# Layer 3 of a four-layer kernel: the low half of a weight block is made by VectorE one block later

**Trace summary.** The page is one execution under the profiler, slowest core; times in us unless marked ns, Lnnn a source line. Parts: engine busy times, 40 slices in busy tenths (PEclk is TensorE's granted clock), DMA queues, the critical chain, the costliest instruction groups (busy, mean ns, idle before and its releaser), DMA issues.

```text
span 2381.0 us, 36140 instructions
## 1 busy us (share of the span) xinstructions
PE 2312.4 (97%) x14230; PEld 1894.7 (80%) x14230; DVE 1349.6 (57%) x2393; ACT 1077.6 (45%) x2066; POOL 33.5 (1%) x40
## 2 busy tenths in 40 slices
PE   8999999999889999999999999999999999999999
PEld 6658878778857999777667788888888887798888
DVE  5454432333646767577886434534434778756776
ACT  4343422223545555545556423522323765655543
POOL 0300000000100000000000000000000000000000
PEclk9999999999999999999999999999999999999999
DMA  8473333333365555255554322222222222154554
GB/s 312 169 272 110 98 115 124 115 126 105 107 230 178 195 177 179 92 197 191 196 207 151 106 97 84 85 98 98 97 95 92 89 89 72 58 164 151 188 184 151
DMA packets 95319, 335.97 MB, mean 141 GB/s; under 512 B 10672, under 2 KB 12720, under 8 KB 95024
## 3 DMA queue, kind: packets, MB, share of 16 engines
q1 hardware_dynamic: 95152, 333.67, 41.3%
HBM read 332.58 MB, written 1.05 MB: 140 GB/s over the span
## 4 chain that ended last, share of the span: by engine, by line
PE 85%; DVE 6%; ACT 5%; issue 2%; DMA 2%; SPq 0%; ACTq 0%; DVEq 0%
PE out L1443 19%; PE out L1444 19%; PE out L1445 19%; PE out L1437 7%; PE out L1441 3%; PE sc L1516 2%; DVE w_lo L1852 2%; DMA raw<-stream 2%; PE pt L1525 1%; PE out L1381 1%; PE pv L1543 1%; ACT w_hi L1582 1%; PE pv L1541 1%; PE pt L1381 1%; PE aux L1341 1%
## 5 line engine op out<-in xcount | busy, mean ns | idle before, releaser
L1443 PE MATMUL out<-act,w_lo 128*128 128x512 f32 (+1 forms) x1816 | 650.3, 358 | 8.8 <-DVE w_lo L1852 3.1
L1582 ACT CAST w_hi<-raw 128x1024 fp32r<-128x1024 f32 (+2 forms) x444 | 453.0, 1023 | 411.5 <-PE out L1445 337.5
L1444 PE MATMUL out<-act,w_hi 128*128 128x512 f32 (+1 forms) x1816 | 637.5, 351 | 0.0
L1445 PE MATMUL out<-act,w_hi 128*128 128x512 f32 (+1 forms) x1816 | 637.1, 351 | 0.0
L1852 DVE TENSOR_TENSOR w_lo<-raw,w_hi 128x1024 fp32r<-128x1024 f32 (+2 forms) x444 | 528.4, 1193 | 126.6 <-ACT w_hi L1582 126.4
L1443 PEld LDWEIGHTS out<-act,w_lo 128*128 128x128 f32 x1816 | 345.5, 190 | 65.3 <-issue 13.3
L1445 PEld LDWEIGHTS out<-act,w_hi 128*128 128x128 f32 x1816 | 345.3, 190 | 45.5
L1444 PEld LDWEIGHTS out<-act,w_hi 128*128 128x128 f32 x1816 | 345.7, 190 | 43.5
L1443 PE MATMUL out<-mix,w_lo 128*128 128x512 f32 (+1 forms) x734 | 261.2, 356 | 1.0 <-DVE mix L2157 1.0
L1444 PE MATMUL out<-mix,w_hi 128*128 128x512 f32 (+1 forms) x734 | 260.1, 354 | 0.0
L1445 PE MATMUL out<-mix,w_hi 128*128 128x512 f32 (+1 forms) x734 | 260.0, 354 | 0.0
(11 more groups left out here) (281 smaller groups left out, 2883.2 us busy)
## 6 DMA issues: line engine op xcount, KB each, us to landing
raw<-stream SPq DMA_DIRECT2D x604, 512.0 KB, 3.5
raw<-stream SPq DMA_DIRECT2D x16, 384.0 KB, 3.1
raw<-stream SPq DMA_DIRECT2D x16, 256.0 KB, 2.7
x<-xin SPq DMA_DIRECT2D x4, 512.0 KB, 5.7
consts<-const SPq DMA_DIRECT2D x1, 1344.0 KB, 8.2
x<-ctx SPq DMA_DIRECT2D x1, 1024.0 KB, 5.9
out<-x SPq DMA_DIRECT2D x8, 128.0 KB, 1.7
consts<-const SPq DMA_DIRECT2D x1, 320.0 KB, 5.6
```

Source lines behind the costliest of these rows:

```text
L1443: nc.tensor.matmul(ps, wl, xh, start=(k == 0), stop=False)
L1444: nc.tensor.matmul(ps, wh, xl, start=False, stop=False)
L1445: ins = nc.tensor.matmul(ps, wh, xh, start=False, stop=(k == s.nk - 1))
L1582: nc.scalar.copy(w_hi[:, number % HL, 0:n], raw[:, place[number] % RAW, 0:n]).then_inc(S["hi_ready"], 1)
```

**Starting point.**

| | before |
|---|---|
| median of 3 runs | 2384.16 us |
| span of the profiled execution | 2381.0 us |
| TensorE (PE) busy, whole span | 2312.4 us, 97% |
| VectorE (DVE) busy | 1349.6 us, 57% |
| ScalarE (ACT) busy | 1077.6 us, 45% |
| L1852, all `w_lo` | 444 instructions, 528.4 us busy |
| L1582, all `w_hi` | 444 instructions, 453.0 us busy |
| mean granted clock of TensorE | 0.992 |

**Task.**

```python
pc = hc @ w_in[i]            # context: conv, q, k, v, gates
px = hx @ w_in[i]            # latent, the same
keys = jnp.concatenate([k_x, k_c], axis=1)
...
s = jnp.einsum('bqhcd,bkhcd->bhcqk', qi, keys) * scale
p = jax.nn.softmax(s, axis=-1)
w = p[:, :, 0] - lam * p[:, :, 1]
...
z = a * jax.nn.sigmoid(g)                      # GLU, then a depthwise convolution of 31 taps
return jax.nn.silu(layernorm(z, ln_g, ln_b))
...
y_conv = conformer_conv(...) @ w_conv_out
y_attn = attn @ w_attn_out
return (g_conv * y_conv + g_attn * y_attn) @ w_out
...
x = x + gx2 * sqrelu_mlp(modulate(rmsnorm(x, norm2_g[i]), sx2, ax2), w_mlp1[i], w_mlp2[i])
```

**Change tried.** On VectorE, `split_due` is called at each block that is not of the feed-forward part or a residual, before VectorE's other work on that block. It made the low half of the block three ahead at once in layers 1 and 3, and in layers 2 and 4, for the roles listed, it noted the block and made its low half at the next call, that is at the next block or at the next unit of the modulation, whichever comes first. Now layer 3 does as layers 2 and 4. The roles in layer 3 are queries and keys ("q"), values ("v"), the convolution's input ("glu"), the gates ("sig") and the products with the gates ("yconv", "yattn"). ScalarE's cast stays where it was, and so do the order of transfers and all of TensorE's work.

```diff
             due = []
 
             def split_due(s=None):
 
 
                 if due:
                     split_lo(due.pop())
                 if s is None:
                     return
-                if s.layer in (1, 3) and s.role in ("q", "v", "pool", "glu", "sig", "yconv", "yattn"):
+                if s.layer in (1, 2, 3) and s.role in ("q", "v", "pool", "glu", "sig", "yconv", "yattn"):
                     due.append(s.number + AHEAD)
                 else:
                     split_lo(s.number + AHEAD)
```

**Forecast.** The prediction took TensorE to set the pace, busy 362.3 of the 370 us from 930 to 1300 us. From 2384.2 us it took off 2.3 for shorter waits and added 1 for later transfers: about 2383 us, range 2376 to 2390.

**Effect.** Slower: a run takes 1.1% more time than it did.

The kernel with the change takes 2412.19 us (median of 4 runs, 2409.3 to 2415.34), beside 2385.78 us for the kernel before on the same chip: ratio 1.0114, 95% interval 1.0095 to 1.0132. It is slower by 1.1%, or 26.4 us. The prediction was 2383 us in a range of 2376 to 2390; the time lies outside.

What follows compares the result with a forecast made beforehand.

Steps and rivals of the forecast that it cites:

- TensorE waits for transfers for 1.5 us; I expect that to grow by about 1 us: Ring of raw weights: a later low half frees its slot later and delays a transfer, adding about 1 us of waits.
- taps of 746 ns: VectorE's order: the low half comes after the block's other work, often three or more convolution taps at 746 ns.
- TensorE should not come to wait for them themselves: Low halves are made up to three blocks ahead, a block being 24 matmuls, so TensorE should not wait for them.
- The clock: Matmul speed on TensorE from 930 to 1300 us: granted clock 1.00 already, and the change does not touch it.
- three waits named as the gain: TensorE's waits for probabilities (3.8 us), a convolution-output product (1.4) and ScalarE's copy (1.5): at most 6.7, about a third won.
- strongest way to the other side: Ring tighter than its waits tell: deferral by a few taps costs some 0.5 us at about 20 blocks, giving 2394 us.
- chance of 0.13 for slower: Whole kernel: the chance given to a time slower by over 0.3%; within 0.3% had 0.72.

**Why the prediction was wrong.**

The prediction was no change (2383 us, 2376 to 2390); the kernel takes 2412.2 us, 1.1% more than before.

**The main cause: slots of the raw ring are freed late.** VectorE's subtraction that makes a low half is also the last read of the block's slot in `raw`, and SyncE fills the slot again only then. In layer 3 the ring carries the units of the modulation too, up to four of them between two weight blocks, and it has four slots. A weight block is fetched three blocks before TensorE needs it, but a unit is read by TensorE as soon as its turn in the ring comes. Where four units lie between two weight blocks, the slot that a low half frees is refilled with the fourth of them, which TensorE reads before the next weight block. TensorE's waits for transfers went from 1.5 to 22.0 us. With every low half made as early as before and only the release of the slot delayed by a mark, the kernel takes 2410.3 us, ratio 1.0099 (1.0078 to 1.012): the whole loss, within the uncertainty, without VectorE's new order. (The 4.1 us that the new order wins and the 3.8 us that it loses elsewhere, both below, nearly cancel.)

**The step that failed: "TensorE waits for transfers for 1.5 us; I expect that to grow by about 1 us".** The term was mis-sized by a factor of 20: it grew by 20.5 us. The step took the wait of before as a measure of how tight the ring was. A small wait says only that transfers were seldom late, not by how much they were early. In the trace before, a weight load waited 0.27 us, until 1047.83 us, for a transfer that had been issued 3.34 us earlier (the median to landing in this stretch is 4.4 us). The margin was already nought there. With the low half of that slot made 3.75 us later, TensorE waited 3.94 us at the same place.

**The delay was also mis-sized: taps of 746 ns were counted, the rope was not.** Behind a block of values, VectorE's list has the rope of the keys before the next place where a due low half is made. The rope waits for TensorE to finish that block and to spread the norm (up to 3.51 us of idle time of VectorE in the kernel after). At the place with the 3.94 us wait, the low half started 3.20 us after the start of that spreading in place of 0.55 us ahead of it; that is the 3.75 us. With the 8 blocks of values alone deferred the kernel takes 2407.1 us (ratio 1.0086); with the 52 others alone 2393.1 us (1.0032). With the change and, besides, due low halves put ahead of the taps, three of the four long waits shrink from about 3.9 to about 2.5 us, so the taps were a part of the delay and the rope the rest. Yet that kernel still takes 2409.0 us (1.0109): TensorE's wait for the probabilities rises from 1.1 to 6.7 us, and its busy time is 10.1 us above that of the kernel before.

**"TensorE should not come to wait for them themselves", said of the low halves, failed once.** The last product before the output projection defers the low half of the third of three blocks that start together, behind its own multiply and add and two more subtractions: TensorE waits 4.0 us in place of 0.2. With only the gates and products of layer 3 deferred the kernel takes 2389.1 us (1.0017, interval 1.0008 to 1.0027); with that one low half made at once, 2382.8 us (1.0, 0.9986 to 1.0014).

**The clock was left out of the sum.** The prediction said that the change does not touch it. It does, through the waits: behind the 3.94 us wait scores take 2.08 us in place of 1.13, and matmuls of 512 columns 0.63 us in place of 0.39, until full speed returns. Windows of 40 us with a wait of 2.9 us or more have a mean granted clock of 0.91 to 0.96, and the same windows of the kernel before have 1.00. TensorE's busy time rose from 2312.4 to 2320.2 us, 7.8 us of the 28.0 us between the two spans. This agrees in kind with the Trainium skill, "TensorE: Matmul & The Clock Gate", Part 1, by which an idle TensorE drops to 1.2 GHz and a busy one runs at 2.4 GHz: the matmuls behind the wait of 4.02 us start 0.43 us apart, and at full speed 0.23 us apart. For back-to-back matmuls of 512 columns the same part of the Trainium skill gives 426.7 and 215.7 ns; the first fits, and the second is a little below the 0.23 us measured here, which is what counts for this kernel.

**What was right.** Two of the three waits named as the gain did shrink: that for the probabilities from 3.8 to 1.1 us and that for the product from 1.4 us to nothing, 4.1 us where 2.3 us were forecast. The third, for ScalarE's copy of the probabilities, stayed at 1.5 us. VectorE's idle time ahead of low halves fell from 88.0 to 24.1 us. The prediction's strongest way to the other side, 2394 us, named the true mechanism, a ring tighter than its waits tell. It laid the delay to a few taps and took 0.5 us at 20 blocks; there were 11 waits of 2.0 us on average, with the clock on top. A chance of 0.13 for slower was far too low for it.

**Left open.** Why the two halves of the roles (22 and 8 us) come with more transfer waits, 16.2 and 11.0 us, than the whole has, 22.0 us, was not taken apart; each figure is from one execution, and that with 11.0 us was the longest of its eight. Why TensorE waits longer for the probabilities once low halves stand ahead of the taps was not taken apart either. And the clock's part was read from the rows, not isolated by a run.

**What to carry to other kernels.**

Before work is moved later, ask what else its end sets free: here the moved instruction was the last reader of a buffer, and the cost came from the refill and not from its result. Judge a ring by the margin of its transfers (landing against the first use, weight loads too) and by how many entries lie between two uses against its slots, not by the waits it shows. Here 31 deferrals where the ring held almost only weight blocks cost nothing (2382.8 us), and 8 where the ring was shared with another stream cost 0.9% (2407.1 us). And "one block later" has to be read as what stands in between, above all a wait for the engine that the transfer feeds.

**What was not expected of the hardware.**

- A single wait cost TensorE more than its length: behind 4.02 us of waiting, the matmuls of 512 columns started 0.43 us apart in place of 0.23 us. The first 14 steps from start to start took 6.19 us where at 0.23 us they take 3.2, about 3.0 us more. Behind waits of up to 1.5 us, in 1120 to 1160 us of the kernel with the change, the granted clock stayed at 1.00. So it did behind the wait of 2.45 us with the low halves ahead of the taps, where the scores took 1.13 us as at full speed.
- The kernel before had such a fall itself, with a granted clock of 0.96 in 1000 to 1040 us and matmuls 0.43 us apart behind its 2.8 us wait for probabilities. With the change that wait is 0.3 us and the same window has 1.00: the change won back there a little of what it lost elsewhere.
